# Two matmuls of 256 columns with the same weights become one of 512, and its two halves are added on the way out

## The edit

For chunks over 256 tokens whose result is taken by one of four kinds of code (row_scaled, sigmoid, resid, copy_y), the high weights multiply the high and the low inputs in one matmul of 512 columns, into the two halves of the bank; the low weights times the high inputs go to the first half as before. High and low inputs now share one tensor. When the chunk is taken out, the second half is added: by ScalarE copying it to the destination and VectorE adding the first half (row_scaled, sigmoid, the first of the copy_y), or by a further VectorE operation (resid, the other copy_y).

```diff
+        self.joined = tok[1] == T and kind in ("row_scaled", "sigmoid", "resid", "copy_y")
+        self.copied = self.joined and (kind in ("row_scaled", "sigmoid") or kind == "copy_y" and arg == 0)
...
-        X = (lambda c: xh[:, c, :], lambda c: xl[:, c, :])
+        X = lambda c: x_parts[:, :, c, :]
...
+                        if g.copied:
+                            dst = g.dst(i) if g.dst else yb[:, i, :]
+                            act.wait_ge(chunk_ready, n + 1)
+                            act.activation(dst, scaled_src(g, i, ps[:, T:2 * T], dst), ACT.Copy).then_inc(second_out, 1)
...
-                            dve.scalar_tensor_tensor(out=dst, in0=scaled_src(g, i, ps, dst), scalar=g.arg,
+                            dve.wait_ge(second_out, g.copied0 + i - g.i0 + 1)
+                            chain(dve.tensor_tensor(dst, dst, scaled_src(g, i, ps, dst), ALU.add))
+                            dve.scalar_tensor_tensor(out=dst, in0=dst, scalar=g.arg,
...
-                            dve.tensor_tensor(g.dst(i), ps[:, 0:T], rb_of[name][0], ALU.mult).then_inc(free(n), 1)
+                            dve.wait_ge(second_out, g.copied0 + i - g.i0 + 1)
+                            chain(dve.tensor_tensor(g.dst(i), g.dst(i), ps[:, 0:T], ALU.add))
+                            dve.tensor_tensor(g.dst(i), g.dst(i), rb_of[name][0], ALU.mult).then_inc(free(n), 1)
...
+                            if g.joined:
+                                chain(dve.scalar_tensor_tensor(
+                                    out=h[:, c, 0:T], in0=ps[:, T:2 * T], scalar=half[:, g.arg, c, 0:1], in1=h[:, c, 0:T],
+                                    op0=ALU.mult, op1=ALU.add))
...
-                                dve.tensor_copy(yb[:, i, :], ps[:, 0:T]).then_inc(free(n), 1)
+                                dve.wait_ge(second_out, g.copied0 + i + 1)
+                                dve.tensor_tensor(yb[:, i, :], yb[:, i, :], ps[:, 0:T], ALU.add).then_inc(free(n), 1)
                             else:
+                                chain(dve.tensor_tensor(yb[:, i, :], yb[:, i, :], ps[:, T:2 * T], ALU.add))
                                 dve.tensor_tensor(yb[:, i, :], yb[:, i, :], ps[:, 0:T], ALU.add).then_inc(free(n), 1)
...
+                        if g.joined:
+                            pe.matmul(ps[0:a1, 0:2 * T], hi, parts_[:, :, 0:T], start=first, stop=last,
+                                      skip_group_check=True)
+                            ins = pe.matmul(ps[0:a1, 0:T], lo, xhi[:, 0:T], start=False, stop=last,
+                                            skip_group_check=True)
+                            trio = ()
```

More of the change, by code:

```diff
@@ L171, in scope, with parts @@
                 return [s.enter_context(nc.sbuf_tensor(n, sh, dt)) for n, sh, dt in tensors]
-        first = [("xh", [P, DC, T2], F32R), ("xl", [P, DC, T2], F32R), ("xt", [P, 4, T], F32),
+        def parts(both):
+            return both[:, 0, :, :], both[:, 1, :, :]
+        first = [("x_parts", [P, 2, DC, T2], F32R), ("xt", [P, 4, T], F32),
                  ("sq", [P, 2, T2], F32), ("hf", [P, 2, T2], F32),
                  ("macc", [P, 2, 2, WB], F32)]
-        xh, xl, xt, sq, hf, macc, hidh, hidl = scope(
-            first + [("hid_high", [P, FH, T2], F32R), ("hid_low", [P, FH, T2], F32R)])
+        x_parts, xt, sq, hf, macc, hid_parts = scope(first + [("hid_parts", [P, 2, FH, T2], F32R)])
+        xh, xl = parts(x_parts)
+        hidh, hidl = parts(hid_parts)
         sa = sq
-        sq4 = scope(first_named(first[:3], "s_") + [("sq4", [P, 4, T2], F32)])[3]
+        sq4 = scope(first_named(first[:2], "s_") + [("sq4", [P, 4, T2], F32)])[2]
         xrows = scope(first_named(first, "i_") + [("pad0", [P, 11 * T2], F32), ("xrows", [P, 4, D], F32), ("vrows", [P, 3, P], F32),
@@ L182, in program @@
                                ("gt5", [8, 512], F32), ("tab", [33, 8], F32),
-                               ("hot", [33, 512], F32), ("mrow", [2, 2, WB], F32)])[7:]
+                               ("hot", [33, 512], F32), ("mrow", [2, 2, WB], F32)])[6:]
         xrows, vrows, lamv, lamp, rpbp, gt5, tab, hot, mrow = xrows
         qr = xt
-        oh, ol, std, cret, qk, vr, gr, att, oc, dx, vsum, vneg = scope(first_named(first[:5], "r_") + [
-            ("ret_high", [P, 4, T2], F32R), ("ret_low", [P, 4, T2], F32R), ("std", [P, T2], F32), ("cret", [P, C_RET], F32),
+        ret_parts, std, cret, qk, vr, gr, att, oc, dx, vsum, vneg = scope(first_named(first[:4], "r_") + [
+            ("ret_parts", [P, 2, 4, T2], F32R), ("std", [P, T2], F32), ("cret", [P, C_RET], F32),
@@ L188, in program @@
             ("qk", [P, 4, T2], F32), ("vr", [P, 4, T2], F32), ("gr", [P, 4, T2], F32),
             ("att", [P, 6, T], F32), ("oc", [P, 4, T2], F32), ("dx", [P, 3, 384], F32),
-            ("vsum", [P, 4, 2], F32), ("vneg", [P, 4], F32)])[5:]
-        nah, nal, nq, nk, nv, tt, pexp, stat = scope(first_named(first[:5], "n_") + [
-            ("nat_high", [P, DC, T], F32R), ("nat_low", [P, DC, T], F32R), ("nq", [P, DC, T], F32),
+            ("vsum", [P, 4, 2], F32), ("vneg", [P, 4], F32)])[4:]
+        oh, ol = parts(ret_parts)
@@ L193, in program @@
+        nat_parts, nq, nk, nv, tt, pexp, stat = scope(first_named(first[:4], "n_") + [
+            ("nat_parts", [P, 2, DC, T], F32R), ("nq", [P, DC, T], F32),
             ("nk", [P, DC, T2], F32), ("nv", [P, 4, D], F32), ("tt", [P, 4, 6, 64], F32),
-            ("pexp", [P, 2, 512], F32), ("stat", [P, 4, 8], F32)])[5:]
-        (yh, yl, yt, sq2, hf2, ah, al, sig, v2, v3, mq, mk, mv, t5, ang, oraw,
+            ("pexp", [P, 2, 512], F32), ("stat", [P, 4, 8], F32)])[4:]
+        nah, nal = parts(nat_parts)
@@ L196, in program @@
+        (y_parts, yt, sq2, hf2, act_parts, sig, v2, v3, mq, mk, mv, t5, ang, oraw,
          pexp2, turned2, stat2) = scope([
-             ("yh", [P, DC, T], F32R), ("yl", [P, DC, T], F32R), ("yt", [P, 4, T], F32), ("sq2", [P, 2, T], F32),
-             ("hf2", [P, 2, T], F32), ("act_high", [P, 12, T], F32R), ("act_low", [P, 12, T], F32R),
+             ("y_parts", [P, 2, DC, T], F32R), ("yt", [P, 4, T], F32), ("sq2", [P, 2, T], F32),
+             ("hf2", [P, 2, T], F32), ("act_parts", [P, 2, 12, T], F32R),
@@ L203, in program @@
              ("stat2", [P, 4, 8], F32)])
+        yh, yl = parts(y_parts)
+        ah, al = parts(act_parts)
         xt_pairs = xt[:, :, :].rearrange("p a b -> p (a b)")
@@ L251, in add @@
             gemms.append(Gemm(*a, **k))
-        X = (lambda c: xh[:, c, :], lambda c: xl[:, c, :])
-        Hd = (lambda c: hidh[:, c, :], lambda c: hidl[:, c, :])
+        X = lambda c: x_parts[:, :, c, :]
         def ffn(l, f, tok, j):
@@ L266, in ffn @@
                 add(f"out{l}{f}{s}", "resid", in_halves(groups, 1) if s and tok[1] == T2 else groups,
-                    (lambda c, s=s: hidh[:, c - s * FH, :], lambda c, s=s: hidl[:, c - s * FH, :]), tok, arg=3 * l + j)
+                    lambda c, s=s: hid_parts[:, :, c - s * FH, :], tok, arg=3 * l + j)
         ffn(0, 0, (0, T2), 0)
         wr = A["ret_w_in"][0]
-        Rt = (lambda c: oh[:, c % 4, :], lambda c: ol[:, c % 4, :])
+        Rt = lambda c: ret_parts[:, :, c % 4, :]
         def ret_out(hh):
@@ L300, in program @@
                 dst=lambda i, g=g: nv[:, i, WB * g:WB * g + WB], arg=1.0)
-        add("nat_o", "resid", A_groups(A["nat_w_o"][0], D), (lambda c: nah[:, c, :], lambda c: nal[:, c, :]),
+        add("nat_o", "resid", A_groups(A["nat_w_o"][0], D), lambda c: nat_parts[:, :, c, :],
             (0, T), arg=4)
         ffn(1, 1, (0, T), 2)
-        Y = (lambda c: yh[:, c, :], lambda c: yl[:, c, :])
+        Y = lambda c: y_parts[:, :, c, :]
         L = (0, T)
@@ L324, in program @@
                                          [("A", 64 * i, 64) for i in range(MH)] + [("A", 512 + P * g, P) for g in range(2)])],
-                (lambda c: ah[:, 8 + c, :], lambda c: al[:, 8 + c, :]), L,
+                lambda c: act_parts[:, :, 8 + c, :], L,
                 dst=lambda i: mq[0:64, i, :] if i < MH else yt[:, i - MH, :],
@@ L331, in program @@
                                           [("A", P * i, P) for i in range(MH)] + [("B", t, vcols) for t in range(2)])],
-                (lambda c: ah[:, 10 + c, :], lambda c: al[:, 10 + c, :]), L,
+                lambda c: act_parts[:, :, 10 + c, :], L,
                 dst=lambda i: mk[0:64, i, :] if i < MH else mv[:, i - MH, :], arg=1.0)
@@ L342, in branch @@
                 add(name, "mix", A_groups(A["w_branch_2"][l, g], WB * (q1 - q0), ((0, 4),), c00=WB * q0),
-                    (lambda c: ah[:, 4 * g + c, :], lambda c: al[:, 4 * g + c, :]), L, arg=g, i0=2 * q0)
+                    lambda c: act_parts[:, :, 4 * g + c, :], L, arg=g, i0=2 * q0)
             for g in range(2):
@@ L351, in program @@
             add(f"mixed{l}", "copy_y", A_groups(A["w_out_2"][l], D),
-                (lambda c: ah[:, c, :], lambda c: al[:, c, :]), L, arg=0)
```

(11 more changed lines are left out.)

## The computation

```python
h = gated_residual(h, ml, 2, swiglu(ada_in(h, ...), ffn_w_in[i, 1], ffn_w_out[i, 1]), 0.5)
...
# second block, twice: a mixer of three attentions, then an MLP
w_in_2      # 1024 x (9 projections of 512, 512, 512, 512, 512, 512, 256, 128, 32, and 3 gates of 1024)
w_branch_2  # 3 x 512 x 1024, each branch times its gate
w_out_2     # 1024 x 1024
w_up_2      # 1024 x 4096, relu squared
w_down_2    # 4096 x 1024
```

## Where the time went without the edit

| | |
|---|---|
| time, median of three runs | 3034.57 us |
| span of the profiled execution | 3033.8 us |
| TensorE busy | 2945.1 us, 97% of the span |
| weight loads busy (beside the matmuls) | 2644.1 us, 87% |
| VectorE busy | 1873.1 us, 62% |
| ScalarE busy | 1173.8 us, 39% |
| chain that ended last | TensorE 83%, VectorE 13%, ScalarE 2% |
| granted TensorE clock, mean over the span | 0.983 |

### Its profile

How to read it: one execution, slowest core, us unless ns; L and a number is a source line. 1 busy time by engine, 2 the same in 40 slices (tenths; PEclk the granted TensorE clock), 3 DMA queues, 4 the chain that set the end, 5 groups by cost and what they waited for, 6 DMA issues and landing times.

```text
span 3033.8 us, 45999 instructions
## 1 busy us (share of the span) xinstructions
PE 2945.1 (97%) x18787; PEld 2644.1 (87%) x18787; DVE 1873.1 (62%) x3502; ACT 1173.8 (39%) x2023; POOL 167.8 (6%) x202
## 2 busy tenths in 40 slices
PE   6999999999999999999999998999999999999998
PEld 4888889888888778888889888999899999999998
DVE  4789875444569997743335445556666756656665
ACT  3322224333342212332223434444555544454543
POOL 2000010000010000100001110000002001001100
PEclk8999999999999999999999999999999999999999
DMA  7456542212226566622424324656345554435452
GB/s 234 136 175 195 168 150 97 72 63 96 70 86 202 168 195 186 204 81 90 114 72 127 99 77 106 182 165 189 107 124 187 167 181 138 139 105 170 158 184 94
DMA packets 509290, 421.40 MB, mean 139 GB/s; under 512 B 18266, under 2 KB 505994, under 8 KB 509080
## 3 DMA queue, kind: packets, MB, share of 16 engines
q1 hardware_dynamic: 506040, 412.33, 44.5%
q0 software_dynamic: 3040, 6.13, 0.8%
HBM read 417.30 MB, written 1.12 MB: 138 GB/s over the span
## 4 chain that ended last, share of the span: by engine, by line
PE 83%; DVE 13%; ACT 2%; issue 2%; DMA 0%; SPq 0%; DVEq 0%; ACTq 0%
PE gemm L2208 74%; DVE macc L1471 5%; DVE w_low L1506 3%; PE aux L2536 1%; PE aux L2375 1%; PE aux L2379 1%; PE aux L2428 1%; PE aux L2559 1%; PE aux L2122 1%; ACT w_high L1015 1%; DVE macc L1478 1%; DVE macc L1465 1%; PE aux L2400 1%; PE gemm L2459 1%; PE aux L2149 0%
## 5 line engine op out<-in xcount | busy, mean ns | idle before, releaser
L1506 DVE TENSOR_TENSOR w_low<-raw,w_high 128x1024 fp32r<-128x1024 f32 (+2 forms) x720 | 763.0, 1101 | 311.1 <-ACT w_high L1015 310.0
L1015 ACT ACTIVATE w_high<-raw 128x1024 fp32r<-128x1024 f32 (+2 forms) x720 | 648.0, 949 | 583.0 <-PE gemm L2208 270.9
L2208 PE MATMUL gemm<-xh,w_high 128*128 128x512 f32 (+1 forms) x1904 | 684.8, 360 | 10.9 <-DVE xl L1544 6.8
L2208 PE MATMUL gemm<-xh,w_low 128*128 128x512 f32 (+1 forms) x1904 | 676.8, 355 | 0.0
L2208 PE MATMUL gemm<-xl,w_high 128*128 128x512 f32 (+1 forms) x1904 | 676.8, 355 | 0.0
L2208 PEld LDWEIGHTS gemm<-xh,w_high 128*128 128x128 f32 x1904 | 363.3, 191 | 60.2 <-issue 10.0
L2208 PEld LDWEIGHTS gemm<-xh,w_low 128*128 128x128 f32 x1904 | 362.9, 191 | 50.8
L2208 PEld LDWEIGHTS gemm<-xl,w_high 128*128 128x128 f32 x1904 | 363.4, 191 | 48.8 <-issue 0.2
L2208 PE MATMUL gemm<-yh,w_high 128*128 128x256 f32 x1216 | 351.9, 289 | 10.3 <-DVE yl L1569 6.8
L2208 PE MATMUL gemm<-yl,w_high 128*128 128x256 f32 x1216 | 346.7, 285 | 0.0
L2208 PE MATMUL gemm<-yh,w_low 128*128 128x256 f32 x1216 | 346.6, 285 | 0.0
(11 more groups left out here) (344 smaller groups left out, 4259.8 us busy)
## 6 DMA issues: line engine op xcount, KB each, us to landing
raw<-in_ffn_w_in SPq DMA_DIRECT2D x176, 512.0 KB, 5.3
raw<-in_w_mod SPq DMA_DIRECT2D x72, 1024.0 KB, 6.6
raw<-in_w_in SPq DMA_DIRECT2D x50, 1024.0 KB, 5.3
raw<-in_w_up SPq DMA_DIRECT2D x32, 1024.0 KB, 5.5
raw<-in_w_down SPq DMA_DIRECT2D x32, 1024.0 KB, 5.2
raw<-in_ffn_w_out SPq DMA_DIRECT2D x32, 768.0 KB, 4.7
raw<-in_ret_w_in SPq DMA_DIRECT2D x24, 1024.0 KB, 5.2
raw<-in_ffn_w_out SPq DMA_DIRECT2D x32, 640.0 KB, 4.2
```

The costliest lines, as they stand in the source:

```text
L1015: act.activation(wh[i % SPL][:, a:b], raw[slot_of["w", i]][:, a:b], ACT.Copy).then_inc(w_high, 1)
L1506: dve.tensor_tensor(wl[slot][:, a:b], raw[slot][:, a:b], wh[i % SPL][:, a:b].bitcast(F32), ALU.subtract).then_inc(w_low, 1)
L2208: ins = pe.matmul(out, l_, r_, start=first and j == 0, stop=last and j == 2)
```

## Forecast, written ahead of the run

Where the change acts, the prediction took TensorE to bound the kernel: 3034.6 - 19 (joined matmuls) + 4 (waited-for ends) + 4 (late weight splits), about 3023 us, range 3013 to 3036.

## Timing with the edit

Run time went up by 0.91%.

The kernel became slower: 3062.6 us, the median of four runs (3059.16 to 3065.72), against 3034.57 us; the ratio is 1.0091 with a 95% interval of 1.0079 to 1.0102. The prediction of 3023 us with a range to 3036 does not hold it.

A forecast was written before the change was run, and what follows sets the result against it.

The forecast's parts named there:

- the ends that are waited for: GEMM ends in nat_o, last feed-forward, mixed, down, mla_c: added eviction shows at about nine, 0.45 us each, 4 us.
- weight splits that come late in the mixer: Mixer, VectorE busy for 173 of 267 us: 4 us added for weight splits that come late.
- the hand-off: Taking a chunk: VectorE's added eviction 0.42 to 0.48 us; where ScalarE copies first, its copy about 0.42 us.
- The rival: 40 chunks beside attention: in-order VectorE and ScalarE put 0.84 us each on the chain, 34 us, about 3056 us; slower 0.12.
- The gain on TensorE: 1584 joined products: 347.0 ns in place of 360.3, 13.3 ns each, 21 us; 19 us after halving those beside attention.
- What held: Joined GEMMs: no column of work goes away; for most chunks the added eviction hides behind 2.8 us of matmuls.

## Looking back

### Why the prediction was wrong

**What the change costs is in taking the results, and that is the main cause.** The change made the kernel 28 us slower. The prediction put 8 us on taking the results: 4 us for the ends that are waited for, 4 us for weight splits that come late in the mixer. With the joined matmuls kept and the results taken as before (the second half of the bank left out) the kernel took 3023.6 us, so taking them in two steps costs 39 us of the change's 3062.6. With VectorE doing its two operations per chunk and no copy on ScalarE (the second half left out where ScalarE copied it) it took 3040.2 us: VectorE's further operation costs 16.5 us. With a copy on ScalarE added to this that VectorE does not wait for it took 3048.6 us, about 8 us more, and the rest, some 15 us, is the two engines waiting for each other. The shares of the last two steps are rough, as the 95% intervals of these runs are 6 to 8 us wide. The joined matmuls give 11.2 us back, and the sum is -11.2 + 16.5 + 8 + 15, the 28 us that were measured.

**The step that failed** is the one from VectorE's busy share to a small price. The prediction read that VectorE was busy for 173 of 267 us in the mixer, and put 4 us on weight splits that come late there, as if the rest were room. But VectorE, ScalarE and GpSimd do one chain of work there in program order: split, take the gate, tanh, split, take the branch, add, split. In the last gate and branch of each mixer one round of that chain, from one taking of a branch to the next, took 8.80 us before the change, TensorE's 24 products in it 8.65 us. There was no room in that stage: TensorE only ran on weights that had been split ahead. With the joined matmuls and the results taken as before a round was 8.80 us too, though TensorE's part fell to about 8.5. VectorE's operations made the round 9.72 us, the hand-off 10.64 us, and TensorE, whose chain had been unbroken there for 57.80 us, now stood in the second mixer 1.17 us for a gate's bank and 1.83 us for the weights of the mixed output behind the gates. The rounds of the other stages were not measured.

**The hand-off was priced as two durations, and it is an order.** Copy and add took 0.38 and 0.42 us, where 0.42 was forecast for each. But the copy of a pair's second chunk stood behind the first chunk's tanh, and that waited for VectorE. With both copies moved ahead of the two tanh, and no operation less, the kernel took 3053.7 us, 9 us less than the change, and the round was 9.73 us, as with no copy. The Trainium skill has a rule that bears on this, in PSUM — Partial Sum Buffer, section "PSUM bank collisions raise a hardware error": ScalarE and VectorE must not touch one bank in the same 32 partitions at once, even to read different columns. By that rule the two halves of a bank could not be taken side by side, and the wait between the copy and the add could be moved but not dropped; in the runs here VectorE waited for the copy wherever both engines took from one bank, so none shows it.

**The rival came nearer, for a partly wrong reason.** The prediction's slower case said that VectorE and ScalarE work in order, so that 40 chunks beside attention put 0.84 us each on the chain, 34 us, and gave 3056 us (its terms, 3034.6 - 19 + 34 + 4, come to 3054). Work in order was right, the place was not. In the traces the products beside attention lost 10.1 us over both mixers, not 34; those of the projections lost 7.2 us (2.7 of them at the end of the feed-forward just ahead) and the last gates with the mixed output 9.1 us, and there is no attention beside those. That its sum lies near the measured 3062.6 us is in good part luck.

**The ends: mis-sized.** The prediction counted nine ends of a GEMM that are waited for, at 0.45 us each. At the end of the last feed-forward VectorE took two chunks in four operations, TensorE stood 1.22 us, and the granted clock then fell to half: 0.83 on the mean of the 10 us there, 1.00 before. Over this stop and the slow stretch behind it the change lost 2.7 us, and the kernel in which only the chunks that VectorE adds by itself are joined lost 2.7 us there too. This is part of why the change did not pay either where VectorE alone adds: with 624 of the 1584 products joined and no copy the kernel took 3037.6 us beside 3035.1, a ratio of 1.0007 (0.9998 to 1.0016).

These are the rows of the windows view before (start:end, length, busy us of the engines, the granted clock after POOL), at the end of the last feed-forward and 20 us on:

```profile
2060.00:2070.00 10.00, 9.95 (x86) 9.90 (x85) 6.47 (x10) 6.21 (x12) 4.16 (x8) 1.00 0.80 249
2080.00:2090.00 10.00, 9.91 (x83) 9.94 (x84) 9.89 (x19) 6.03 (x9) 0.00 (x0) 1.00 0.93 237
```

And after; TensorE had stood 1.22 us before the first fall of the clock and 1.85 us, until VectorE had taken a projection, before the second:

```profile
2060.00:2070.00 10.00, 8.78 (x46) 7.51 (x45) 7.33 (x12) 5.42 (x11) 4.84 (x9) 0.83 0.97 309
2080.00:2090.00 10.00, 8.88 (x42) 7.72 (x43) 9.71 (x19) 6.66 (x13) 0.00 (x0) 0.83 0.73 171
```

The lower clock carries a part of the loss that the prediction did not have. The granted clock, as a mean over the span, was 0.983 to 0.985 in the runs of the kernel before and in those with the matmuls alone, and 0.978 to 0.981 in the four runs of the change. Times the span, that is 45 to 52 us lost to the lower level before and 58 to 67 us in the change, some 15 us more between the middles. This is an estimate of the most that came that way, as a slow stretch costs nothing where nobody waits for TensorE. TensorE's busy time agrees: the same matmuls kept it busy for 2934.5 us with the results taken as before and for 2945.5 us in the change, which is the 2945.1 us from before the change again.

**The gain on TensorE: right in kind, too large.** The prediction took 13.3 ns a product from stretches that hold only matmuls of 512 columns (226.9 ns) or only of 256 (120.1 ns), and 19 us in all. In the mixed stream the joined matmul took 235 ns and the other 117, 352 ns where three matmuls of 256 columns took 360.3, so a product saved about 8 ns, and the matmuls alone gave 11.2 us. The Trainium skill, in TensorE: Matmul & The Clock Gate, section "Back-to-back issue gap", gives an isolated matmul 2.5 ns beside its columns at 2.4 GHz. The matmuls here are not isolated, as each has its weight load before it, and 226.9 ns for 512 columns and 120.1 for 256 leave 13.3 ns beside the columns: the measurement decides.

**What held:** no column of work went away, and in the MLPs, where a chunk's 2.8 us of matmuls cover its taking, the first lost 0.2 us and the second gained 1.0.

### What to carry to other kernels

Read room for more work on an in-order engine from the length of the round that it shares with others, against the bound engine's part of that round, and not from its busy share. A result that two engines take in turn costs the wait in both directions and all that stands behind it in each queue; if it must be so, put all first halves ahead of anything that waits for the second. Weigh a saving of some nanoseconds per matmul against an eviction of 0.4 us per chunk: eight products saved 0.06 us here, and only a stage with slack hides the rest.

### What the runs showed of the hardware that was not expected

A matmul's price depends on its neighbours: 226.9 ns for 512 columns among its like and 235 ns between matmuls of 256 columns, which took 120.1 ns among their like and 117 ns there. What makes the difference was not found. Whether the 512 input columns lay in one run or two made no measurable difference (3024.5 and 3023.6 us).

Stops of TensorE of 1.22 and 1.85 us at the start of the first mixer were each followed within a microsecond by a stretch at a granted clock of 0.5, the 1.2 GHz level, in which a joined product took 0.64 us and not 0.35: a late eviction can be paid a second time in the clock. Not every stop was: one of 1.94 us ahead of the first mixer's mixed output, and one of 1.20 us in the kernel before the change, were followed by no fall.
